# Scores of two heads issued alternately on the two 64-row halves of the array, in a one-core network of six blocks

## The chip, the cores and the metric

The kernel runs on one core of a Trainium2 chip, in float32. The metric is the device time of one launch in microseconds, the median of several runs; the profile is one more execution, in which every instruction is recorded.

## What is computed

Two stacked networks run over one sequence of 512 tokens of width 1024: first an RG-LRU block with an MLP and a forgetting-attention block with an MLP; then, with 16 meta tokens put in front (528 tokens), an RWKV-7 block with a convolutional feed-forward and a stick-breaking attention block with one more. The change touches stick-breaking attention alone, 16 heads of dimension 64:

```python
scale = dh ** -0.5
key_pos = jnp.arange(lp)
def one_block(args):
    q_blk, blk = args
    z = jnp.einsum('bhqd,bhkd->bhqk', q_blk, k).astype(jnp.float32) * scale
    q_pos = blk * BLOCK + jnp.arange(BLOCK)
    valid = (key_pos[None, :] < q_pos[:, None]) & (key_pos[None, :] >= PAD)
    log_1m = jnp.where(valid, jax.nn.log_sigmoid(-z), 0.0)
    log_after = lax.cumsum(log_1m, axis=3, reverse=True) - log_1m
    w = jnp.where(valid, jnp.exp(jax.nn.log_sigmoid(z) + log_after), 0.0)
    return jnp.einsum('bhqk,bhkd->bhqd', w.astype(v.dtype), v)
```

## The kernel before

Each engine runs its own instruction stream, written out stage by stage; semaphores are the only order between engines. `stage_stick` (line 2568) makes queries, keys (Strassen-like products of seven, line 272) and values (line 1201), and then attends. Keys lie as `kT[128 rows, pair of heads, token]`: rows 0 to 63 are the even head of a pair, rows 64 to 127 the odd one. Queries lie as `q[128, pair, 2, token]`: for each head a whole column block with the other head's 64 rows zero, so that a score matmul contracts over all 128 rows. GpSimd zeroes `q` once (line 2899), and the helper `q_add` (line 2811) writes each product tile with two VectorE operations of 64 rows. Scores are stored transposed, keys down and queries across, in the blocks of the causal triangle only.

The work is cut into 32 units, two a head. Unit 2n (low, 416 columns) holds the queries 16 to 271 of head n in PSUM bank 4 or 5; unit 2n+1 (high, 928 columns) the rest, in the bank pair 0/1 or 2/3. For one unit:

- `scores(u)` on TensorE (matmuls of line 2658): 3 matmuls for a low unit, of 256, 144 and 16 columns, and 5 for a high one, of 256, 256, 256, 144 and 16. A float32 matmul stands in the trace as two weight loads and two matmul records, so 6 and 10 records.
- `masks(u)` on VectorE (line 2850): three small additions.
- `soft(u)` on ScalarE (lines 2758, 2760, 2762): Abs, Exp and Ln. Then `softplus(u)` on VectorE (line 2856), and for the high unit sums on GpSimd (lines 2911 to 2916).
- `triangle(u)` on TensorE (line 2678): suffix sums by a triangular matrix, added into the same bank.
- `weight(u)` on ScalarE (line 2777): Exp, which reads the bank for the last time; it counts up `w_s`.
- `values(f)` on TensorE (line 2707), once for a pair of heads: the two heads' matmuls alternate on the two 64-column halves of the array.

The order on TensorE, for head n: triangle(2n), scores(2n+3), triangle(2n+1), scores(2n+4), and for even n above 0 values(n/2 - 1). `scores(u)` waits until `w_s` is at least u - 3, so that the bank is free. ScalarE takes, strictly in order, weight(2n), soft(2n+3), weight(2n+1), soft(2n+4). VectorE takes masks(2n+3), softplus(2n+2), masks(2n+4), softplus(2n+3). The 16 meta queries of all heads go first, in one small set (lines 2712 to 2728, and bank 6).

Of the kernel before, what the change touches and what calls it, by code (L numbers as in the profile page):

```python
# [6 lines left out]
ALU = mybir.AluOpType  # L7
# [3 lines left out]
P = 128  # L11
D = 1024
KT = D // P
SEQ = 512
META = 16
TOK = SEQ + META
HEADS = 16
# [2549 lines left out]
def stage_stick(k):  # L2567
# [15 lines left out]
    KP = 5 * P  # L2583
    NL, NH = 416, 928
    at = KT * TOK
    q = k.work(at, KT, 2, TOK); at += KT * 2 * TOK
    kT = k.work(at, KT, KP); at += KT * KP
    v = k.work(at, 5, D); at += 5 * D
    o = k.work(at, KT, TOK); at += KT * TOK
# [16 lines left out]
    zl = [k.bank[4], k.bank[5]]  # L2606
    zh = [k.pp[i].rearrange("p a b -> p (a b)") for i in range(2)]
    zeroed = k.sem("sb_zeroed")
    minus_s = k.sem("sb_minus_made")
    q_sums, k_sums, o_sums = (weight_steps(k, 2) for _ in range(3))  # L2610
    q_in, k_in, o_in = (input_steps(k, 4) for _ in range(3))
# [17 lines left out]
    def zcols(u):  # L2629
        n, high = u // 2, u % 2  # L2630
        return zh[n % 2][:, 0:NH] if high else zl[n % 2][:, 0:NL]
# [5 lines left out]
    def pe(e):  # L2637
        def ready(base, sem, parts):
            def f(i, kk):
                if i in (ONE, TWO):  # L2640
                    if sem is not None:
                        e.wait_ge(sem, base + 2 * kk + i + 1)
                else:
                    if i in NEEDS:
                        parts.wait(e, NEEDS[i])
            return f

        product_seven(e, k, "sb_q", X, S, T[:3], hw, ready(hb, k.h_ready, q_in), q_sums)
        product_seven(e, k, "sb_k", kvn, S, T, hw, ready(0, k.kvn_ready, k_in), k_sums)
        turn_roots(e, k, "sb_roots", spans)  # L2650
        product_tokens(e, k, "sb_v", lambda kt, a, b: kvn[:, kt, a:b], lambda kt: None)
        for g in range(last_tile - NB, last_tile):
            was_read(e, k, g)
        e.wait_ge(minus_s, 3)
        e.wait_ge(zeroed, 3)

        def score(n, z, c, b, t0, t1, start=False):
            return e.matmul(z[:, c:c + t1 - t0], kT[:, n // 2, b * P:(b + 1) * P], q[:, n // 2, n % 2, t0:t1], start=start,  # L2658
                            stop=False, skip_group_check=True)

        def scores(u):
            n, high = u // 2, u % 2
            if u >= 4:
                e.wait_ge(w_s, u - 3)
            z = zcols(u)
            if high:
                score(n, z, 0, 0, 272, TOK, True)
                score(n, z, 256, 1, 272, TOK)
                score(n, z, 512, 2, 272, TOK, True)
                score(n, z, 768, 3, 384, TOK)  # L2670
                score(n, z, 912, 4, 512, TOK).then_inc(z_s, 1)
            else:
                score(n, z, 0, 0, 16, 272, True)
                score(n, z, 256, 1, 128, 272)
                score(n, z, 400, 2, 256, 272).then_inc(z_s, 1)

        def less(z, c, m, t):
            return e.matmul(z[:, c:c + t.shape[1]], m, t, start=False, stop=True, skip_group_check=True)  # L2678

        def triangle(u):  # L2680
            n, high = u // 2, u % 2
            e.wait_ge(sp_s, u + 1)
            z, s = zcols(u), span(sp[:, :, :], 2 * (n % 2) + high)
            if high:
                less(z, 0, ntri[:, :], s[:, 0:512])
                less(z, 512, ntri[:, :], s[:, 512:NH])
                less(z, 624, nones[:, :], s[:, 768:912])
                less(z, 752, nones[:, :], s[:, 912:928])
                less(z, 896, nones[:, :], s[:, 912:928])
                e.wait_ge(carry_s, n + 1)  # L2690
                less(z, 256, nones[:, :], carry[:, n % 2, 1, :])
                less(z, 0, nones[:, :], carry[:, n % 2, 0, :]).then_inc(tri_s, 1)
            else:
                less(z, 0, ntri[:, :], s)
                less(z, 112, nones[:, :], s[:, 256:400])
                less(z, 240, nones[:, :], s[:, 400:416])
                less(z, 384, nones[:, :], s[:, 400:416]).then_inc(tri_s, 1)

        def values(f):
            e.wait_ge(w_s, 4 * f + 4)  # L2700
            e.wait_ge(o_s, 1 if f == 1 else max(f, 1))
            for i, (b, c0, c1, o0) in enumerate(((0, 0, 256, 0), (1, 256, 400, 112), (2, 400, 416, 240), (0, 416, 672, 256),
                                                 (1, 672, 928, 256), (2, 928, 1184, 256), (3, 1184, 1328, 368),
                                                 (4, 1328, 1344, 496))):
                for p in range(2):
                    h = 2 * f + p
                    mm = e.matmul(k.bank[6 + f % 2][p * HD:(p + 1) * HD, o0:o0 + c1 - c0], v[:, b, h * HD:(h + 1) * HD],  # L2707
                                  w[:, h % 3, c0:c1], start=i == 0, stop=i == 7, skip_group_check=True)
            mm.then_inc(o_full, 1)

        for h in range(HEADS):
            e.matmul(k.bank[6][0:META, h * META:(h + 1) * META], kT[:, h // 2, 0:META], q[:, h // 2, h % 2, 0:META],
                     start=h == 0, stop=False, skip_group_check=True)
        e.matmul(k.bank[6][0:META, 0:2 * P].rearrange("p (h t) -> p h t", t=META), k.ident[0:META, 0:META],
                 k.mask_lt[0:META, 0:META].rearrange("p (h t) -> p h t", h=1).to_broadcast([META, HEADS, META]),
                 start=False, stop=False, skip_group_check=True).then_inc(zm_s, 1)
        for u in range(3):
            scores(u)
        e.wait_ge(zm_s, 2)
        e.matmul(k.bank[6][0:META, 0:2 * P], ntri[0:META, 0:META], sM[0:META, :], start=False, stop=True,  # L2720
                 skip_group_check=True).then_inc(trim_s, 1)
        for n in range(HEADS):
            triangle(2 * n)
            if n == 0:
                e.wait_ge(wm_s, 1)
                for h in range(HEADS):
                    r = h % 2 * HD
                    mm = e.matmul(k.bank[7][r:r + HD, h // 2 * META:(h // 2 + 1) * META], v[0:META, 0, h * HD:(h + 1) * HD],
                                  wM[0:META, h * META:(h + 1) * META], start=True, stop=True)
                mm.then_inc(o_full, 1)  # L2730
            if n + 1 < HEADS:
                scores(2 * n + 3)
            triangle(2 * n + 1)
            if n + 2 < HEADS:
                scores(2 * n + 4)
            if n and n % 2 == 0:
                values(n // 2 - 1)
        values(KT - 1)
        e.wait_ge(o_s, KT + 1)
        product_seven(e, k, "sb_out", o, So, To, hw, ready(0, None, o_in), o_sums)  # L2740

    def act(e):
# [7 lines left out]
        was_read(e, k, seventh(k, "sb_q", 1, THREE))  # L2750
        for n in range(2):
            keep_first(e, k, "sb_k", n, ta, hw)
        e.wait_ge(zeroed, 3)
        was_read(e, k, B["sb_roots"])
        read_tokens(k, "sb_v", e, "act", v, k.small[:, 50:55])

# [38 lines left out]
            keep_first(e, k, "sb_out", n, ta, hw)  # L2795

    def dve(e):
        e.wait_ge(zeroed, 1)

        def q_add(n):  # L2800
            def add(e, quarter, w, y, op, g):
                f, cols = pair_tile(quarter, n), slice(quarter[1] * hw, (quarter[1] + 1) * hw)
                ins = e.tensor_tensor(product_, w, y, op)
                if g is None:
                    link(e, k, ins)
                else:
                    freed(k, g, ins)
                    was_read(e, k, g)
                for h in range(2):
                    r = slice(h * HD, (h + 1) * HD)  # L2810
                    link(e, k, e.scalar_tensor_tensor(q[r, f:f + 2, h, cols], product_[r, :, :], HD ** -0.5,
                                                      by_token(k, quarter, hw)[r, :, :], ALU.mult, ALU.mult))
            return add

        def k_add(n):
# [19 lines left out]
        for part in range(2):  # L2835
            weight_sums(e, k, "sb_k", 0, S, k_sums, part)
        k_inputs((3,))
        e.wait_ge(zeroed, 3)
        combine(e, k, "sb_k", 0, ta, ua, hw, k_add(0), middle=lambda e: weight_sums(e, k, "sb_k", 1, S, k_sums, 0))
        weight_sums(e, k, "sb_k", 1, S, k_sums, 1)  # L2840
        combine(e, k, "sb_k", 1, ta, ua, hw, k_add(1))
# [2 lines left out]
        read_tokens(k, "sb_v", e, "dve", v, k.small[:, 50:55])  # L2844

        def masks(u):
            e.wait_ge(z_s, u + 1)
            for c, m0, m1 in ((512, 16, P), (768, 0, P), (912, 0, 16)) if u % 2 else ((0, 16, P), (256, 0, P), (400, 0, 16)):
                z = zcols(u)[:, c:c + m1 - m0]
                e.tensor_tensor(z, z, k.mask_lt[:, m0:m1], ALU.add).then_inc(masked_s, 1)  # L2850
# [45 lines left out]
    def pool(e):  # L2896
        for g in before:
            was_read(e, k, g)
        e.memset(q, 0.0).then_inc(zeroed, 1)
        e.memset(kT[:, :, TOK:KP], 0.0).then_inc(zeroed, 1)  # L2900
        e.memset(v[:, 4, :], 0.0).then_inc(zeroed, 1)
        e.memset(nones, -1.0).then_inc(minus_s, 1)
# [173 lines left out]
```

## Time and profile before

| | us |
|---|---|
| median of 3 runs | 3097.01 (3094.31 to 3097.84) |
| the profiled execution | 3099.01 |
| span of its trace | 3096.8 |

| engine | busy us (share of the span) |
|---|---|
| PE, matmuls | 2999.5 (97%) |
| PEld, weight loads | 2550.5 (82%) |
| DVE | 1796.2 (58%) |
| ACT | 650.6 (21%) |
| POOL | 412.7 (13%) |

The chain that ended last lies on PE for 90% of the span. The units of attention take about 145 us, from 2465 to 2610. The heading for TensorE's granted clock in the tables of windows is PEclk: 1.00 is 2.4 GHz, 0.50 is 1.2 GHz. PE in a row is the matmul itself and PEld its weight load; on a timeline the start of the first weight load of a block is where the block begins, and the distance to the next block's is what the block takes.

### The profile page before, as it was taken

What the parts mean: (1) busy time and instruction counts of PE and PEld (TensorE: products, weight loads), DVE (VectorE), ACT (ScalarE), POOL (GpSimd) and SP (SyncE); (2) the same over time, 40 slices, a digit from 0 to 9 for tenths busy, and PEclk for the clock granted to TensorE, in tenths of its full rate; (3) what the DMA queues carried; (4) which work ended last, traced back from release to release, by engine and by line L of the source; (5) the groups of instructions that cost most, each with busy time, mean ns of one, the idle gap of its engine ahead of it and who ended that gap; (6) DMA issues with size and microseconds to landing.
All of it is one profiled execution on the core that took longest, in us unless ns stands there. A gap on an engine that the chain in (4) does not pass through costs nothing.

```text
span 3096.8 us, 42240 instructions
## 1 busy us (share of the span) xinstructions
PE 2999.5 (97%) x18070; PEld 2550.5 (82%) x18070; DVE 1796.2 (58%) x2345; ACT 650.6 (21%) x1186; POOL 412.7 (13%) x390
## 2 busy tenths in 40 slices
PE   6989999999999999989989999999999999999998
PEld 5878888888778888878778878888888777888887
DVE  4656645455566653532566667887555134888754
ACT  1311100021431100002336531211010164111201
POOL 2112210120001210020023300111110011111101
PEclk9999999999999999999999999999999999999999
DMA  4222231322102223121100022223222100222320
GB/s 121 68 65 85 82 108 56 96 69 69 41 28 82 82 82 109 55 82 43 61 1 4 4 91 82 82 82 102 75 82 82 55 1 25 67 91 90 102 75 28
DMA packets 207574, 209.48 MB, mean 68 GB/s; under 512 B 8997, under 2 KB 206333, under 8 KB 207389
## 3 DMA queue, kind: packets, MB, share of 16 engines
q1 hardware_dynamic: 207356, 206.76, 20.9%
q8 instruction: 143, 2.34, 0.3%
q14 instruction: 43, 0.34, 0.0%
q10 hardware_dynamic: 32, 0.03, 0.0%
HBM read 204.65 MB, written 2.10 MB: 67 GB/s over the span
## 4 chain that ended last, share of the span: by engine, by line
PE 90%; DVE 5%; ACT 2%; issue 1%; POOL 1%; SPq 1%; DMA 0%; POOLq 0%; DVEq 0%; ACTq 0%
PE pp L272 57%; PE pp L149 15%; PE pp L1201 4%; PE pp L2678 2%; PE pp L2658 1%; PE pp L1966 1%; PE pp L1313 1%; PE pp L1949 1%; PE pp L1625 1%; DVE arena L348 1%; PE pp L1921 1%; PE pp L2707 1%; PE pp L1336 1%; PE pp L2329 1%; DVE rs L823 1%
## 5 line engine op out<-in xcount | busy, mean ns | idle before, releaser
L272 PE MATMUL pp<-arena 128*128 128x264 f32 (+1 forms) x8400 | 1853.3, 383 | 10.5 <-DVE arena L329 6.8
L272 PEld LDWEIGHTS pp<-arena 128*128 128x128 f32 x8400 | 1594.8, 190 | 267.7 <-DVE arena L329 8.8
L149 PE MATMUL pp<-arena 128*128 128x256 f32 (+5 forms) x2144 | 480.4, 384 | 9.7 <-DVE arena L1047 8.0
L149 PEld LDWEIGHTS pp<-arena 128*128 128x128 f32 (+4 forms) x2144 | 398.3, 187 | 88.0 <-issue 14.5
L832 POOL TENSOR_TENSOR sq<-sq 128x512 f32<-128x512 f32 (+1 forms) x48 | 80.6, 1679 | 751.0 <-ACT sq L812 747.7
L360 ACT COPY arena<-pp 128x528 f32<-128x528 f32 (+1 forms) x60 | 34.9, 582 | 612.8 <-PE pp L272 545.4
L348 DVE TENSOR_TENSOR arena<-arena 128x256 f32<-128x256 f32 (+5 forms) x176 | 152.7, 890 | 6.1 <-POOL arena L2559 2.4
L2485 ACT ACTIVATE arena<-arena,par 128x528 f32<-128x528 f32 x88 | 68.1, 821 | 385.8 <-DVE arena L2516 385.8
L2559 POOL TENSOR_TENSOR arena<-arena 128x528 f32<-128x528 f32 x44 | 72.1, 1638 | 494.5 <-DVE arena L2528 494.5
L1201 PE MATMUL pp<-arena 128*128 128x256 f32 (+1 forms) x576 | 125.8, 380 | 0.0
L1171 POOL TENSOR_TENSOR arena<-arena 128x1024 f32<-128x1024 f32 x32 | 83.4, 2608 | 316.4 <-ACT arena L1119 273.2
L380 DVE TENSOR_TENSOR arena<-arena,pp 128x528 f32<-128x528 f32 (+1 forms) x60 | 41.8, 697 | 142.7 <-PE pp L272 140.9
L1201 PEld LDWEIGHTS pp<-arena 128*128 128x128 f32 (+1 forms) x576 | 102.8, 180 | 22.2 <-issue 2.6
L321 DVE TENSOR_TENSOR arena<-arena 128x1024 f32<-128x1024 f32 (+2 forms) x60 | 115.5, 1925 | 5.4 <-DVE arena L316 0.5
L2510 DVE TENSOR_TENSOR arena<-arena,pp 128x528 f32<-128x528 f32 x88 | 61.6, 700 | 92.8 <-PE pp L272 92.7
L316 DVE TENSOR_TENSOR arena<-arena 128x1024 f32<-128x1024 f32 (+2 forms) x60 | 90.5, 1508 | 18.2 <-DMA arena<-in_ffn_down_dram 16.7
L1132 DVE TENSOR_TENSOR arena<-arena,pp 128x512 f32<-128x512 f32 x64 | 43.8, 684 | 93.3 <-PE pp L272 93.2
L812 ACT ACTIVATE sq<-x 128x512 f32<-128x512 f32 (+1 forms) x64 | 37.9, 632 | 282.7 <-DVE x L911 175.9
L326 DVE TENSOR_TENSOR arena<-arena 128x1024 f32<-128x1024 f32 (+2 forms) x60 | 94.3, 1571 | 1.2
L911 DVE TENSOR_TENSOR x<-x,pp 128x528 f32<-128x528 f32 (+1 forms) x40 | 28.0, 701 | 111.0 <-PE pp L272 110.4
L329 DVE TENSOR_TENSOR arena<-arena 128x1024 f32<-128x1024 f32 (+2 forms) x60 | 92.2, 1538 | 0.0
L920 DVE TENSOR_TENSOR arena<-arena,pp 128x512 f32<-128x512 f32 x32 | 22.0, 687 | 117.7 <-PE pp L272 117.7
(290 smaller groups left out, 2900.6 us busy)
## 6 DMA issues: line engine op xcount, KB each, us to landing
arena<-in_mlp_w_dram SPq DMA_DIRECT2D x64, 1024.0 KB, 5.5
arena<-in_ffn_up_dram SPq DMA_DIRECT2D x44, 1024.0 KB, 5.1
arena<-in_ffn_down_dram SPq DMA_DIRECT2D x16, 1408.0 KB, 7.3
arena<-in_fox_w_in_dram SPq DMA_DIRECT2D x12, 1024.0 KB, 5.3
arena<-in_lru_w_in_dram SPq DMA_DIRECT2D x8, 1024.0 KB, 7.0
arena<-in_lru_w_out_dram SPq DMA_DIRECT2D x4, 1024.0 KB, 5.2
arena<-in_fox_w_out_dram SPq DMA_DIRECT2D x4, 1024.0 KB, 5.3
arena<-in_rw_wk_dram SPq DMA_DIRECT2D x4, 1024.0 KB, 7.6
```

What stands on the lines that cost most here:

```text
L149: mm = pe.matmul(bank[0:m, h, 0:r.shape[1]], slot[0:kp, kk, j * P:j * P + m], r, start=kt == 0, stop=kt == nk - 1)
L272: return pe.matmul(k.pp[seventh(k, name, n, i) % NB][:, j, 0:hw], stationary[i][:, kk, j * P:(j + 1) * P], moving[i][:, kk, :], start=kk = ...
L316: dve.tensor_tensor(a21, a11, a21, ALU.subtract).then_inc(summed.sem, 1)
L321: dve.tensor_tensor(s2, a22, a21, ALU.subtract).then_inc(summed.sem, 1)
L326: dve.tensor_tensor(s4, a12, s2, ALU.subtract).then_inc(summed.sem, 1)
L329: dve.tensor_tensor(a11 if s1 is None else s1, s2, a11, ALU.add).then_inc(summed.sem, 1)
L348: dve.tensor_tensor(o, x, y, op).then_inc(parts.sem, 1)
L832: e.tensor_tensor(k.sq[:, 2, 0:W], k.sq[:, 2, 0:W], k.sq[:, f % 2, 0:W], ALU.add).then_inc(k.sq_added, 1)
L1171: e.tensor_tensor(pairs(p), pairs(p), pairs(p), ALU.mult).then_inc(squared, 1)
L1201: mm = pe.matmul(k.pp[g % NB][0:b - a, j % 2, 0:GW], stationary(kt, a, b), k.ring[:, u % RING, kt, 0:GW], start=kt == 0, stop=kt == KT - 1)
L2485: e.activation(cv[:, i, :], ub[:, i, 0:TOK], ACT.Identity, scale=pcol(k, f"ffn_w{l}0", f), bias=pcol(k, f"ffn_b{l}", f)).then_inc(tap, 1)
L2559: e.tensor_tensor(hid[:, 2 * n + j, :], cv[:, slot(n, True, j), :], cv[:, slot(n, False, j), :], ALU.mult).then_inc(hid_s, 1)
```

## The change

Queries are stored like the keys, without zeros (`q[128, pair, token]`). A score matmul takes the 64 rows of its head, so even heads use the upper half of the array and odd ones the lower half. In the loop, scores(2n+3), a high unit of head n+1, and scores(2n+4), a low unit of head n+2 and so of the other half, are issued together and alternately by `two_scores`, between triangle(2n) and triangle(2n+1), and values(n/2 - 1) moves in front of them. The joint wait is `w_s` at least 2n+1, which is weight(2n). The high units count up a semaphore of their own. The meta scores are issued in two sets of eight heads, each followed by a wait for its own end. The zeroing of `q` goes, and `q_add` writes with one operation of 128 rows.

```diff
-    q = k.work(at, KT, 2, TOK); at += KT * 2 * TOK
+    q = k.work(at, KT, TOK); at += KT * 2 * TOK
...
+        LOW = ((0, 0, 16, 272), (256, 1, 128, 272), (400, 2, 256, 272))
+        HIGH = ((0, 0, 272, TOK), (256, 1, 272, TOK), (512, 2, 272, TOK), (768, 3, 384, TOK), (912, 4, 512, TOK))
+
+        def score(u, i):
+            n, parts = u // 2, HIGH if u % 2 else LOW
+            c, b, t0, t1 = parts[i]
+            r = slice(n % 2 * HD, (n % 2 + 1) * HD)
+            mm = e.matmul(zcols(u)[:, c:c + t1 - t0], kT[r, n // 2, b * P:(b + 1) * P], q[r, n // 2, t0:t1],
+                          start=c % 512 == 0, stop=False, skip_group_check=True)
+            if i == len(parts) - 1:
+                mm.then_inc(zh_s if u % 2 else z_s, 1)
...
+        def two_scores(u):
+
+            e.wait_ge(w_s, u - 2)
+            score(u, 0)
+            score(u + 1, 0)
+            score(u, 1)
+            score(u, 2)
+            score(u + 1, 1)
+            score(u, 3)
+            score(u + 1, 2)
+            score(u, 4)
...
-        for h in range(HEADS):
-            e.matmul(k.bank[6][0:META, h * META:(h + 1) * META], kT[:, h // 2, 0:META], q[:, h // 2, h % 2, 0:META],
-                     start=h == 0, stop=False, skip_group_check=True)
+        for p in range(2):
+            r = slice(p * HD, (p + 1) * HD)
+            for h in range(p, HEADS, 2):
+                mm = e.matmul(k.bank[6][0:META, h * META:(h + 1) * META], kT[r, h // 2, 0:META], q[r, h // 2, 0:META],
+                              start=h == 0, stop=False, skip_group_check=True)
+            mm.then_inc(rows_s, 1)
+            e.wait_ge(rows_s, p + 1)
...
-            if n + 1 < HEADS:
+            if n and n % 2 == 0:
+                values(n // 2 - 1)
+            if n + 2 < HEADS:
+                two_scores(2 * n + 3)
+            elif n + 1 < HEADS:
+                e.wait_ge(w_s, 2 * n)
                 scores(2 * n + 3)
             triangle(2 * n + 1)
-            if n + 2 < HEADS:
-                scores(2 * n + 4)
-            if n and n % 2 == 0:
-                values(n // 2 - 1)
...
-                for h in range(2):
-                    r = slice(h * HD, (h + 1) * HD)
-                    link(e, k, e.scalar_tensor_tensor(q[r, f:f + 2, h, cols], product_[r, :, :], HD ** -0.5,
-                                                      by_token(k, quarter, hw)[r, :, :], ALU.mult, ALU.mult))
+                link(e, k, e.scalar_tensor_tensor(q[:, f:f + 2, cols], product_, HD ** -0.5, by_token(k, quarter, hw),
+                                                  ALU.mult, ALU.mult))
...
-            e.wait_ge(z_s, u + 1)
+            e.wait_ge(zh_s if u % 2 else z_s, u // 2 + 1)
...
-        e.memset(q, 0.0).then_inc(zeroed, 1)
```

## Rows read from the trace of the kernel before

**Rows 1.** Table of windows, a stretch of two heads: start:end us, then busy us.

```profile
2499.00:2516.00 17.00, 17.00 (x112) 13.52 (x110) 5.97 (x18) 11.63 (x17) 3.36 (x8) 1.00 0.01 1
```

**Rows 2.** Groups by line, 2499.9 to 2516.9: busy us, mean ns | idle before, releaser.

```profile
L2678 PE MATMUL pp<-arena 128*128 128x16 f32 (+4 forms) x44 | 9.8, 368 | 0.0
L2758 ACT ACTIVATE arena<-pp 128x928 f32<-128x928 f32 (+1 forms) x4 | 2.9, 732 | 3.3 <-DVE pp L2850 3.3
L2777 ACT ACTIVATE arena<-pp 128x416 f32<-128x416 f32 (+1 forms) x4 | 2.9, 717 | 1.8 <-PE pp L2678 1.8
```

**Rows 3.** Timeline of weight loads (start us, us taken): where each block begins.

```profile
2496.32 1.08 PEld L2658 LDWEIGHTS pp<-arena 128*128 128x128 f32 x6
2497.43 2.53 PEld L2707 LDWEIGHTS pp<-arena 128*64 128x64 f32 x32
2499.99 0.30 PEld L2678 LDWEIGHTS pp<-arena 128*128 128x128 f32 x2
2501.38 1.84 PEld L2658 LDWEIGHTS pp<-arena 128*128 128x128 f32 x10
2503.14 0.30 PEld L2678 LDWEIGHTS pp<-arena 128*128 128x128 f32 x2
2506.15 1.08 PEld L2658 LDWEIGHTS pp<-arena 128*128 128x128 f32 x6
2507.15 0.30 PEld L2678 LDWEIGHTS pp<-arena 128*128 128x128 f32 x2
```

**Rows 4.** Timeline of the other engines beside one high block of scores.

```profile
2501.41 1.92 PE L2658 MATMUL pp<-arena 128*128 128x256 f32 x10
2501.59 0.52 ACT L2777 ACTIVATE arena<-pp 128x416 f32<-128x416 f32 x1 [1.77 <-PE pp L2678]
2503.36 0.56 DVE L2850 TENSOR_TENSOR pp<-pp,mask_lt 128x112 f32<-128x112 f32 x3 [2.55 <-PE pp L2658]
2503.95 0.94 ACT L2758 ACTIVATE arena<-pp 128x928 f32<-128x928 f32 x1 [1.84 <-DVE pp L2850]
2506.82 0.93 ACT L2777 ACTIVATE arena<-pp 128x928 f32<-128x928 f32 x1
2507.97 0.52 ACT L2758 ACTIVATE arena<-pp 128x416 f32<-128x416 f32 x1 [0.22 <-DVE pp L2850]
2509.55 0.50 ACT L2777 ACTIVATE arena<-pp 128x416 f32<-128x416 f32 x1
```

**Rows 5.** Timeline in the RWKV stage: 16 records that alternate between 64-row halves.

```profile
1654.69 1.16 PE L1921 MATMUL pp<-arena 64*128 64x128 f32 x16 [0.46 <-ACT arena L2195]
```

**Rows 6.** Timeline of PE where it had been idle: start, us taken, [idle before].

```profile
2473.67 1.89 PE L2728 MATMUL pp<-arena 16*64 16x16 f32 x32 [1.87 <-ACT arena L2785]
2475.49 3.65 PE L2658 MATMUL pp<-arena 128*128 128x256 f32 x10
...
2648.30 2.08 PE L272 MATMUL pp<-arena 128*128 128x264 f32 x7 [2.08 <-DVE arena L329]
...
1614.28 0.94 PE L1921 MATMUL pp<-arena 64*128 64x128 f32 x12 [1.55 <-ACT arena L2189]
...
3081.36 1.13 PE L743 MATMUL pp<-sq,ones 128*128 128x264 f32 x4 [3.05 <-POOL sq L832]
```

**Rows 7.** Windows after those idle times; the third number from the end is PEclk.

```profile
2475.50:2478.90 3.40, 3.40 (x12) 2.86 (x10) 0.29 (x1) 0.00 (x0) 0.00 (x0) 0.50 0.00 0
2649.80:2653.10 3.30, 3.30 (x9) 2.58 (x8) 0.41 (x1) 0.00 (x0) 0.00 (x0) 0.50 0.00 0
1614.30:1617.70 3.40, 3.40 (x68) 3.09 (x70) 1.97 (x4) 1.47 (x4) 0.00 (x0) 1.00 0.02 7
3081.40:3084.80 3.40, 3.40 (x23) 3.09 (x24) 0.65 (x1) 0.94 (x2) 0.00 (x0) 1.00 0.00 0
```

**Rows 8.** Timeline of the start of the stage, three engines.

```profile
2293.10 7.14 POOL L2899 MEMSET arena<- 128x8448 f32 x1
2302.49 3.45 DVE L823 RECIPROCAL rs<-rs 128x528 f32<-128x528 f32 x1
2306.71 1.44 DVE L2811 SCALAR_TENSOR_TENSOR arena<-arena,rs 64x528 f32<-64x528 f32 x2
2306.73 38.55 PE L272 MATMUL pp<-arena 128*128 128x264 f32 x172 [0.46 <-DVE arena L2803]
```

**Rows 9.** Timeline of PE at the meta scores.

```profile
2463.94 0.95 PE L2712 MATMUL pp<-arena 128*16 128x16 f32 x32 [0.88 <-DVE arena L1223]
```

More of the change, by code:

```diff
@@ L2608, in stage_stick @@
     zeroed = k.sem("sb_zeroed")
+    zh_s = k.sem("sb_later_scores")
+    rows_s = k.sem("sb_meta_rows")
     minus_s = k.sem("sb_minus_made")
@@ L2654, in pe @@
         e.wait_ge(minus_s, 3)
[L2655 to L2659, printed above, removed]
-        def scores(u):
[L2662 to L2675, printed above, removed]
+        e.wait_ge(zeroed, 2)
+        LOW = ((0, 0, 16, 272), (256, 1, 128, 272), (400, 2, 256, 272))
[8 more added lines that the diff above has]
+                mm.then_inc(zh_s if u % 2 else z_s, 1)
+        def scores(u):
+            for i in range(5 if u % 2 else 3):
+                score(u, i)
+        def two_scores(u):
[8 more added lines that the diff above has]
+            score(u, 4)
         def less(z, c, m, t):
@@ L2752, in act @@
             keep_first(e, k, "sb_k", n, ta, hw)
-        e.wait_ge(zeroed, 3)
+        e.wait_ge(zeroed, 2)
         was_read(e, k, B["sb_roots"])
@@ L2797, in dve @@
     def dve(e):
-        e.wait_ge(zeroed, 1)
         def q_add(n):
@@ L2837, in dve @@
         k_inputs((3,))
-        e.wait_ge(zeroed, 3)
+        e.wait_ge(zeroed, 2)
         combine(e, k, "sb_k", 0, ta, ua, hw, k_add(0), middle=lambda e: weight_sums(e, k, "sb_k", 1, S, k_sums, 0))
```

## The prediction

> **What bounds the kernel now.** I read the page first (PE 97% busy, the chain on PE), then the stretch that the change touches. The table of windows shows PE busy for all of 17.00 us in a stretch of two heads and ACT for 11.63 [rows 1]. The groups by line say the same from the other side: PE never waits before a triangle, while ACT waits 3.3 us for masks and 1.8 us for triangles [rows 2]. So attention is bound by TensorE's issue, and the question is whether it stays so. The starts of weight loads give the blocks [rows 3]: high scores 2501.38 to 2503.14 = 1.76 us, high triangle to 2506.15 = 3.01, low scores to 2507.15 = 1.00, low triangle 2499.99 to 2501.38 = 1.39, values 2497.43 to 2499.99 = 2.56, once for two heads. Two heads cost 2 x (1.76 + 3.01 + 1.00 + 1.39) + 2.56 = 16.9 us, with what the array loses at changes of form 17.0. The other engines' chain of one iteration is on the timeline [rows 4] and is used below.
>
> **The paired scores on PE.** Removed: 1.76 + 1.00 = 2.76 us a head. Added: eight alternated matmuls on the two halves. The trace before has no pair of unequal length, so I bound it. Above: no overlap, 2.76. Below: half, 1.38, which the lengths (928 against 416 columns) can't reach, since the high unit alone is 1.76 on its half. The nearest row has alternated 64-row halves: 16 records in 1.16 us, of which the last takes 0.27, so 0.06 us a record of 128 columns [rows 5]; the block of high scores spends 1.76 / 10 = 0.18 on a record of mostly 256 columns [rows 3], so the halves clearly run side by side. I take 1.76 plus 0.1 for the first load, which nothing covers. A change of form costs another 0.1: six records of low scores take 1.11 us when values follow (2496.32 to 2497.43) and 1.00 when a triangle follows [rows 3]. From its start to the triangle's start the pair is then 1.95 us. PE's own work falls by 0.8 us a head, 11 us over the 14 pairs, if PE stays the bound.
>
> The Trainium skill's page TensorEngine Tiling (Array Packing), section Overview, gives up to 2x for a contraction of 64 rows or fewer. By it the pair would be 1.38 us and the forecast some 5 us lower; the trace's row for equal lengths agrees with a doubling, but here the lengths differ.
>
> **The new wait.** The pair needs bank 4 or 5 of head n free, so it waits for weight(2n), which ScalarE can start only once triangle(2n), the block just before it on PE, has ended. Before, scores(2n+3) stood there, whose wait was long met, and covered this. Behind the wait on PE stand the pair and triangle(2n+1); behind those, through the masks, stands ScalarE. That closes a loop, one turn per head: pair, masks, soft(2n+3), weight(2n+1), soft(2n+4), weight(2n+2), next pair. Its length, with the pair's start as 0 [rows 4]: last record ends at 2.0 (1.75 to its start, 0.26 for itself); masks and their semaphores 0.62 (2501.41 + 1.92 = 2503.33 to 2503.95), at 2.65; soft of the high unit 2.87 (2503.95 to 2506.82), at 5.5; weight 0.93 and 0.03, at 6.5; soft of the low unit 1.58 (2507.97 to 2509.55), at 8.05; weight 0.50 and 0.05 for the semaphore, at **8.6 us**. Of this ScalarE is busy for all but the pair and its masks, with no slack to recover.
>
> PE in the same turn: pair 1.95, high triangle 3.0, low triangle 1.4, so at 6.4 it reaches the wait. In odd iterations it then idles to 8.6. In even ones values (2.56 and two changes of form) fill the hole and overrun it: 6.4 + 0.1 + 2.56 + 0.1 = **9.2 us**. Two heads cost 8.6 + 9.2 = 17.8 against 17.0. From the first pair to the 14th there are 7 odd and 6 even turns: 7 x 8.6 + 6 x 9.2 = 115.4, against 13 x 7.16 + 6 x 2.66 = 109.0 before: +6.4. The first block of scores runs at half clock before (3.65 us for 10 records [rows 6]) and I take it that the first pair does too, so that cancels.
>
> **Meta scores.** 32 records take 0.95 us [rows 9]. Two sets of 16 cost as much, plus twice the wait for their own end: a last record of 0.2 to 0.3, a semaphore and a load. Between 0.2 and 0.8 us; I take 0.55, in full, because masks, ScalarE and PE all stand behind it. The tail, from the last pair on, has the same blocks less one low unit's scores, while its last high unit waits longer for ScalarE: -0.3. Sum so far 6.4 + 0.55 - 0.3 = +6.6.
>
> **The clock.** The idle time of PE in each of the 7 odd turns is 8.6 less 6.4 and the 0.3 of the last record: 1.9 to 2.0 us. Before, after 1.87 us of idling and small matmuls the granted clock was 0.50, that is 1.2 GHz, and after 2.08 us too; after 1.55 us it stayed at 1.00, as it once did after 3.05 us [rows 6, 7]. So a hole of this size usually costs the clock, not always. Price from the same place: the ten records of high scores took 3.65 us at 0.50 and 1.92 at 1.00 [rows 4, 6], so 1.7 us; I take 1.5, since the stretch at 0.50 can begin inside the hole. It falls on the pair or on triangle(2n+1), both of which stand on the loop. I take 5 falls of 7: +7.5 us. Bounds: none, 0; all seven, each with twice the length, 21.
>
> **What is hidden.** The memset of q (7.14 us on POOL, 2293.10 to 2300.24) ends before VectorE is done with its reciprocal at 2305.94, and PE's only wait there is for the bank that the following addition reads [rows 8]: 0. `q_add` has 8 calls, each losing one of two operations of 0.72 us, 5.8 us of VectorE; PE runs on without a wait for 38.55 us beside them [rows 8]: 0, at most 0.1.
>
> **The sum.** The profiled execution took 3099.0 (span 3096.8 and 2.2 around it); +6.6 + 7.5 gives 3113.1. It lies 2.0 above the median of the runs, so the forecast for the median is **3111**.
>
> **Rivals.**
> (a) The loop binds, the clock holds or falls once: 3097.0 + 6.6 = 3103.6, up to 3105. For it: one row of 3.05 us without a fall, and the holes are near the limit. Against: 1.87 and 2.08.
> (b) The halves don't overlap in float32 at these widths, or the alternation is lost at unequal lengths: the pair costs 2.85 instead of 1.86 on the loop, 14 x 1.0 more: 3125 with falls, 3117 without. Against: rows 5.
> (c) Falls last longer than one block, or catch two blocks: 3118 to 3125.
> (d) The other side. The wait for weight(2n) is met before PE reaches it and PE stays the bound: its 11 us come back, 3086 to 3088. It decides at one point: ScalarE's turn, pair and masks included, would have to be under PE's 7.7 us (7.0 in blocks, half a values block, less 0.8 and the form changes), and it is 8.6 by durations that scarcely vary. That would need a ScalarE operation to be 15% shorter, or masks that overlap it, which nothing shows.
> (e) Some middle: the pair shorter than I take it (down to 1.4 us, 14 x 0.4 = -5.6) and no falls, 3098; within 0.2%.
>
> The same page's section Tiling Modes says that changing the mode drains the array. By that rule alone each turn has more drains than before; the trace's price for one, 0.1 us, is in the turn already.
>
> **How the numbers follow.** Forecast 0.55 (own range 3106 to 3117); (a) 0.20; (b) 0.08; (c) 0.07; (d) 0.05; (e) 0.05. A measurement of this kernel can tell about 0.2%, 6.2 us, from no change. Slower by more, over 3103.2: forecast, (b), (c) and somewhat over half of (a), 0.82. Within: the rest of (a) and (e), 0.13. Faster: (d), 0.05. The range 3101 to 3124 leaves out (d), (e) and the end of (b).
>
> **What will show it.** Right: L2707 and the pair's line wait for ACT L2777 seven times, about 2 us each; the starts of the pairs lie 8.6 and 9.2 us apart, more where PEclk is 0.50; the pair of 16 records takes 1.9 to 2.1 us; ACT has no wait before low soft units; PEclk shows 0.50 in some windows between 2480 and 2600; the products of queries are as long as before. Wrong: PE busy throughout attention (then d), a pair near 2.8 us (b), or PEclk 1.00 throughout (a).

## Result, and the profile after

| | us |
|---|---|
| before, median | 3097.01 (3092.84 to 3097.84, 5 runs) |
| changed, median | 3108.02 (3104.81 to 3114.16, 5 runs) |
| ratio | 1.0042, 95% interval 1.0031 to 1.0053 |
| changed, the profiled execution | 3114.16, span 3112.4 |

The change makes the kernel slower by 11 us. The profiled execution is the slowest of the five, so its trace shows more of the loss (14.7 us within attention, from the meta scores to the last block of values) than a usual run has. Groups by line over attention, 2465 to 2620 (busy us, mean ns | idle before, releaser); they answer to [rows 2]:

```profile
L2687 PE MATMUL pp<-arena 128*128 128x16 f32 (+4 forms) x352 | 83.1, 391 | 0.4 <-DVE arena L2867 0.4
L2665 PE MATMUL pp<-arena 64*128 64x256 f32 (+2 forms) x256 | 38.8, 379 | 12.8 <-ACT arena L2791 12.8
L2772 ACT ACTIVATE arena<-pp 128x416 f32<-128x416 f32 (+2 forms) x33 | 23.6, 715 | 63.2 <-DVE pp L2861 52.0 <-PE pp L2727 11.3
L2791 ACT ACTIVATE arena<-pp 128x416 f32<-128x416 f32 (+1 forms) x32 | 22.9, 715 | 9.1 <-PE pp L2687 9.1
```

L2665 is the score matmul, L2687 the triangle, L2716 the values, L2791 weight(u), L2772 the first step of soft(u), L2861 the masks. The scores now idle 12.8 us for weight(2n), seven times 1.7 to 1.85. The timeline of PE over one even and one odd turn (start us, us taken, [idle before]), which answers to [rows 3]:

```profile
2553.02 2.63 PE L2716 MATMUL pp<-arena 128*64 128x256 f32 x32
2555.58 1.93 PE L2665 MATMUL pp<-arena 64*128 64x256 f32 x16
2557.44 4.67 PE L2687 MATMUL pp<-arena 128*128 128x512 f32 x22
2563.97 1.93 PE L2665 MATMUL pp<-arena 64*128 64x256 f32 x16 [1.85 <-ACT arena L2791]
2565.83 4.67 PE L2687 MATMUL pp<-arena 128*128 128x512 f32 x22
2570.43 2.63 PE L2716 MATMUL pp<-arena 128*64 128x256 f32 x32
2572.99 1.93 PE L2665 MATMUL pp<-arena 64*128 64x256 f32 x16
```

Pairs start at 2555.58, 2563.97 and 2572.99: turns of 8.39 and 9.02 us, 17.41 for two heads against 17.0 [rows 1]. A pair takes 1.86 us (2563.97 to 2565.83), where the two units took 2.76. ScalarE in the same odd turn, to be read beside [rows 4]:

```profile
2563.41 0.50 ACT L2791 ACTIVATE arena<-pp 128x416 f32<-128x416 f32 x1
2566.53 0.94 ACT L2772 ACTIVATE arena<-pp 128x928 f32<-128x928 f32 x1 [2.62 <-DVE pp L2861]
2569.40 0.92 ACT L2791 ACTIVATE arena<-pp 128x928 f32<-128x928 f32 x1
2570.22 0.51 ACT L2772 ACTIVATE arena<-pp 128x416 f32<-128x416 f32 x1
2571.80 0.50 ACT L2791 ACTIVATE arena<-pp 128x416 f32<-128x416 f32 x1
```

weight(2n) ends at 2563.91, the pair starts at 2563.97; from there ScalarE waits only for the pair and its masks. Last, the head of attention on PE, and windows (the third number from the end is PEclk), which answer to [rows 6, 7]:

```profile
2462.91 1.17 PE L2723 MATMUL pp<-arena 64*16 64x16 f32 x32 [0.87 <-DVE arena L1223]
2464.89 6.43 PE L2665 MATMUL pp<-arena 64*128 64x256 f32 x22
2472.46 2.90 PE L2687 MATMUL pp<-arena 128*128 128x416 f32 x8 [0.17 <-DVE arena L2867]
2477.59 3.65 PE L2665 MATMUL pp<-arena 64*128 64x256 f32 x16
```
```profile
2464.40:2471.20 6.80, 6.80 (x24) 5.47 (x22) 1.43 (x7) 3.09 (x7) 0.00 (x0) 0.50 0.32 109
2471.20:2478.00 6.80, 6.22 (x45) 4.40 (x47) 2.47 (x7) 4.79 (x8) 1.67 (x4) 0.50 0.00 0
2478.00:2484.80 6.80, 6.80 (x22) 4.65 (x21) 1.52 (x8) 2.87 (x3) 0.00 (x0) 0.50 0.00 1
2508.80:2512.20 3.40, 3.40 (x6) 1.66 (x7) 1.46 (x7) 2.80 (x3) 0.00 (x0) 0.51 0.03 5
```

TensorE's granted clock falls just behind the meta scores, at 2464.4, and stays at 1.2 GHz for 20.4 us; it falls again behind some of the seven waits (called holes below), as at 2508.8. Before, the first three units of scores ran at full clock, and half clock came only behind the first triangle, from 2472.2 to 2479.0. In a row of windows the length of the stretch comes first and PE's busy time next.

Where the time lies in this execution, between marks that both kernels have:

| stretch | before | changed | difference |
|---|---|---|---|
| meta scores to first unit's scores | 1.41 | 1.98 | +0.6 |
| first scores to first triangle | 4.88 | 7.57 | +2.7 |
| first triangle to first pair (before: unit 3) | 5.26 | 5.13 | -0.1 |
| 13 turns, first to 14th | 110.84 | 121.19 | +10.4 |
| last turns, to the last values | 20.6 | 21.9 | +1.3 |

Thirteen turns at full clock are 7 x 8.39 + 6 x 9.02 = 112.8. The other 8.4 us are half clock: 3.4 in the first turn (11.78 instead of 8.39 us), 1.7, and 3.3 (two turns of 10.7 and 12.3 instead of 9.02); one more fall, 1.7, lies in the last turns. Before, 1.8 of its 110.84 were half clock.

### The profile page after: what moved, and what is told of

Read it like the earlier page. It is cut to its first block, busy times and chain, and to the rows that moved or that the text cites. A ratio compares the mean times of both kernels' runs of the same rounds, so it can differ in the third digit from the quotient of the medians.

```text
span 3112.4 us, 42230 instructions
## 1 busy us (share of the span) xinstructions
PE 3005.1 (97%) x18070; PEld 2551.7 (82%) x18070; DVE 1790.1 (58%) x2337; ACT 648.2 (21%) x1186; POOL 405.8 (13%) x389
## 4 chain that ended last, share of the span: by engine, by line
PE 90%; DVE 6%; ACT 2%; issue 1%; SPq 1%; POOL 0%; DMA 0%; POOLq 0%; DVEq 0%; ACTq 0%
PE pp L272 57%; PE pp L149 14%; PE pp L1201 4%; PE pp L2687 2%; PE pp L1966 1%; PE pp L2665 1%; PE pp L1313 1%; PE pp L1949 1%; PE pp L1625 1%; DVE arena L348 1%; PE pp L1921 1%; PE pp L2716 1%; PE pp L1336 1%; PE pp L2329 1%; DVE rs L823 1%
## 5 line engine op out<-in xcount | busy, mean ns | idle before, releaser
L1132 DVE TENSOR_TENSOR arena<-arena,pp 128x512 f32<-128x512 f32 x64 | 43.8, 684 | 93.3 <-PE pp L272 93.3
L2528 DVE SCALAR_TENSOR_TENSOR arena<-arena,par 128x528 f32<-128x528 f32 x88 | 88.3, 1003 | 3.1
```

The source lines that it names most:

```text
L2528: e.scalar_tensor_tensor(o, ub[:, i, 2:TOK + 2], pcol(k, f"ffn_w{l}2", f), o, ALU.mult, ALU.add).then_inc(conv, 1)
```

## Experiments

### The layout without the pairs

```diff
-            if n and n % 2 == 0:
-                values(n // 2 - 1)
-            if n + 2 < HEADS:
-                two_scores(2 * n + 3)
-            elif n + 1 < HEADS:
-                e.wait_ge(w_s, 2 * n)
+            if n + 1 < HEADS:
+                if n:
+                    e.wait_ge(w_s, 2 * n)
                 scores(2 * n + 3)
             triangle(2 * n + 1)
+            if n + 2 < HEADS:
+                e.wait_ge(w_s, 2 * n + 1)
+                scores(2 * n + 4)
+            if n and n % 2 == 0:
+                values(n // 2 - 1)
```

> The changed kernel's storage of queries and its 64-row score matmuls, with the old order on TensorE: high scores between the triangles, low scores behind, values last, nothing alternated. Theory (the loop through weight(2n), and the clock in its holes, cost the 11 us): both are gone, what stays is the longer set of meta scores, 0.6 us, and perhaps a longer stretch at half clock at the start: 3097 to 3101, PE without idle time before L2687 and the scores. Rival (the layout itself costs: 64-row matmuls and their changes of form): most of the 11 us stays, 3105 or more.

Measured: 3106.76 us, ratio 1.0035 (1.0023 to 1.0047). My theory missed it: the layout without any loop is as slow as the change. The loads on its timeline show part of the reason (other rows left out):

```profile
2502.39 1.83 PEld L2665 LDWEIGHTS pp<-arena 64*128 64x128 f32 x10
2504.25 0.30 PEld L2687 LDWEIGHTS pp<-arena 128*128 128x128 f32 x2
...
2507.56 0.97 PEld L2665 LDWEIGHTS pp<-arena 64*128 64x128 f32 x6 [0.33 <-issue]
2508.55 0.30 PEld L2687 LDWEIGHTS pp<-arena 128*128 128x128 f32 x2
2510.05 1.83 PEld L2665 LDWEIGHTS pp<-arena 64*128 64x128 f32 x10
```

High scores with the change of form behind them take 1.86 us, not 1.76; the low triangle 1.50 (2508.55 to 2510.05), not 1.39. High triangle and low scores together take 4.30 (2504.25 to 2508.55), not 4.01. PE has no wait there: a head costs 0.1 + 0.3 + 0.1 = 0.5 us more, with four changes of form. The 0.3 holds two of them, and the mark decides how they share it: by the starts of the loads it all lies behind the high triangle (2504.25 to 2507.56 is 3.31 us, for 3.01 before), but before, the low scores' first load began 0.21 us ahead of their first matmul, and here it doesn't. Two heads take 17.9 us, more than the changed kernel's 17.4. The start of attention is at half clock here too (PEclk 0.50 from 2466.3 to 2480). Attention takes 151.0 us in the trace, 8.0 more than before.

### The pair in turn, not alternated

```diff
             e.wait_ge(w_s, u - 2)
-            score(u, 0)
-            score(u + 1, 0)
...
-            score(u, 4)
+            scores(u)
+            scores(u + 1)
```

> The changed kernel, but the two units of a pair are issued one after the other instead of alternately; wait and order are the same. Theory (the pair lies on the loop, and alternation overlaps the halves): the pair goes from 1.86 to about 2.8 us and each of 14 turns grows by as much: 3108 + 13 = 3121, 3117 to 3125. Rival (alternation brings nothing, or the pair isn't on the path that binds): 3108 within 2.

Measured: 3122.68 us, 1.0089 (1.0075 to 1.0103), 14.7 above the change.

```profile
2521.13 2.47 PE L2665 MATMUL pp<-arena 64*128 64x256 f32 x16
2523.53 4.67 PE L2681 MATMUL pp<-arena 128*128 128x512 f32 x22
2529.92 2.47 PE L2665 MATMUL pp<-arena 64*128 64x256 f32 x16 [1.72 <-ACT arena L2785]
```

The total is as expected and the way there isn't. The pair takes 2.40 us (2521.13 to 2523.53), not 2.8, so that some of it overlaps even in turn; two heads take 18.36 us, +0.95, which is 6 us over 13 turns. The rest is half clock, which the trace has five times in the loop. So alternation is worth about 0.5 us a turn at full clock, and the pair does lie on the path that binds.

### The holes filled

```diff
+            if n % 2 and n + 2 < HEADS:
+                f = (n - 1) // 2
+                e.wait_ge(o_s, max(f, 1))
+                for _ in range(4):
+                    e.matmul(k.bank[6 + f % 2][:, 0:256], nones[:, :], v[:, 0, 0:256], start=True, stop=True,
+                             skip_group_check=True)
             if n + 2 < HEADS:
                 two_scores(2 * n + 3)
```

> The changed kernel with four matmuls of 256 columns, whose result nobody reads, in front of the wait of every odd turn, where TensorE idles 1.85 us. They take 1.7 us and write an output bank that is free. Theory (the holes cost the clock on top of the loop): the granted clock stays at 1.00 from 2490 on, turns stay 8.4 and 9.0 us, 3 to 4 falls of 1.7 us vanish: 3102 to 3105. Rival (the loop alone makes the 11 us, the falls cost nothing): 3108 or, as the fillers can delay the pair, a little more.

Measured: 3106.94 us, 1.0035 (1.0022 to 1.0047); it was expected at 3102 to 3105, and against the change's 1.0042 the intervals overlap. The windows show full clock from 2505 on, where the changed kernel has 0.85:

```profile
2472.00:2485.00 13.00, 12.42 (x66) 8.81 (x65) 4.38 (x16) 6.97 (x10) 1.67 (x4) 0.50 0.00 1
2485.00:2505.00 20.00, 20.00 (x128) 15.74 (x127) 5.29 (x16) 11.91 (x18) 3.36 (x8) 0.96 0.00 1
2505.00:2530.00 25.00, 24.95 (x160) 19.23 (x159) 9.13 (x26) 16.16 (x24) 5.03 (x12) 1.00 0.01 2
```

Turns stay at 8.39 and 9.02 us, so the fillers delay nothing. Attention takes 151.1 us in this trace against 157.7 of the changed one and 143.0 before. The half clock in the head is still there, from 2466.2 on.

### The wait behind two high matmuls

```diff
-            e.wait_ge(w_s, u - 2)
+            if u > 3:
+                e.wait_ge(w_s, u - 3)
             score(u, 0)
-            score(u + 1, 0)
             score(u, 1)
+            e.wait_ge(w_s, u - 2)
+            score(u + 1, 0)
             score(u, 2)
             score(u + 1, 1)
             score(u, 3)
             score(u + 1, 2)
             score(u, 4)
```

> The changed kernel, but a pair starts with two high matmuls that wait only for what they need (w_s of u - 3), and the wait for weight(2n) stands behind them, before the low unit's first; the other six alternate. Theory (the wait for weight(2n) at the head of the pair closes the loop): the loop loses 0.8 us, odd turns go from 8.4 to about 7.6 us, even ones stay near 8.9 (values bind there), holes shrink below 1.4 us and cost the clock less often: 3098 to 3102. Rival (the pair is bound by something else, such as the masks or the place of values): 3106 or more.

Measured: 3097.88 us, 1.0008 (0.9999 to 1.0016): 10 us below the change.

```profile
2550.55 1.13 PE L2665 MATMUL pp<-arena 64*128 64x256 f32 x4
2552.47 1.07 PE L2665 MATMUL pp<-arena 64*128 64x256 f32 x12 [0.79 <-ACT arena L2793]
2553.47 4.67 PE L2689 MATMUL pp<-arena 128*128 128x512 f32 x22
2558.08 2.63 PE L2718 MATMUL pp<-arena 128*64 128x256 f32 x32
2560.64 1.93 PE L2665 MATMUL pp<-arena 64*128 64x256 f32 x16
2562.50 4.67 PE L2689 MATMUL pp<-arena 128*128 128x512 f32 x22
2567.10 0.70 PE L2665 MATMUL pp<-arena 64*128 64x256 f32 x2
```

Two heads take 16.55 us (2550.55 to 2567.10), 0.9 less, as worked out, and the hole has shrunk from 1.85 to 0.79 us; one fall is left in its loop. This shows the place of the wait as the cause of the slower turns. They give back 6 us over the loop; the rest of the 10 isn't taken apart, and half clock behind one hole instead of three is the likely part of it.

### Only the meta scores in two sets, in the kernel before

```diff
-        for h in range(HEADS):
-            e.matmul(k.bank[6][0:META, h * META:(h + 1) * META], kT[:, h // 2, 0:META], q[:, h // 2, h % 2, 0:META],
-                     start=h == 0, stop=False, skip_group_check=True)
+        for p in range(2):
+            r = slice(p * HD, (p + 1) * HD)
+            for h in range(p, HEADS, 2):
+                mm = e.matmul(k.bank[6][0:META, h * META:(h + 1) * META], kT[r, h // 2, 0:META], q[r, h // 2, h % 2, 0:META],
+                              start=h == 0, stop=False, skip_group_check=True)
+            mm.then_inc(rows_s, 1)
+            e.wait_ge(rows_s, p + 1)
```

> The kernel before with one part of the change alone: the meta scores in two sets of eight heads, each on its 64 rows and followed by a wait for its own end. Theory A (this part starts the half-clock stretch of 13.7 to 20.5 us that stood at the head of attention in all five traces with the two sets, against 6.8 us in the trace of before): PEclk 0.50 begins within 5 us of the meta scores and lasts over 10 us; the time is 3 to 5 us above before. Theory B (the early fall is chance, or comes from the 64-row scores of the first units): 0.3 to 0.8 us above before, the stretch as in before.

Measured: 3096.63 us, 1.0007 (0.9998 to 1.0016), no different from before, and attention 2.3 us longer in the trace.

```profile
2463.40:2470.20 6.80, 6.80 (x21) 5.37 (x20) 1.38 (x7) 3.04 (x7) 0.00 (x0) 0.50 0.33 113
2470.20:2477.00 6.80, 4.83 (x52) 3.76 (x51) 2.52 (x7) 4.84 (x8) 1.68 (x4) 1.00 0.00 1
```

Neither theory holds as put. The early fall comes with the two sets in this trace, but the clock is back at 2470.2, after 6.8 us, near the end of the same 22 records of scores on 128 rows that in the changed kernel, on 64 rows, leave it at 0.50 until 2484.8. (Here it falls once more, from 2477.1 to 2480.3.) This is one trace against one. Of the ten traces with 64-row scores and no fillers in the head, all have a half-clock stretch there; it begins 1.5 to 4.4 us after the first meta score, in some of them only among the scores, and lasts 13.7 to 20.5 us.

### The waits between the meta sets covered

```diff
+        e.matmul(k.bank[6][0:META, 0:2 * P].rearrange("p (h t) -> p h t", t=META), k.ident[0:META, 0:META],
+                 k.mask_lt[0:META, 0:META].rearrange("p (h t) -> p h t", h=1).to_broadcast([META, HEADS, META]),
+                 start=True, stop=False, skip_group_check=True)
         for p in range(2):
...
+            if p == 0:
+                mm.then_inc(rows_s, 1)
+                scores(0)
+                e.wait_ge(rows_s, 1)
+        mm.then_inc(zm_s, 1)
```

> The changed kernel, with its meta scores rearranged so that TensorE waits for nothing of its own: the mask first, then the even heads' set, then the low unit of head 0, then the odd heads' set. Theory A (the two waits and their thin matmuls bring the early half-clock stretch): it shrinks to under 10 us, the time falls from 3108 to 3103 to 3106. Theory B (the thin matmuls behind 0.9 us of idling bring it whatever the order): 3107 to 3109.

Measured: 3105.04 us, 1.0035 (1.0023 to 1.0046). The time lies where theory A put it, the clock doesn't: PEclk is 0.50 from 2460.0 to 2480.5, as long as before the edit, and attention takes 158.3 us against 157.7. So in this trace PE's waits for itself aren't what brings the fall; the 2 to 3 us are within what the runs scatter.

### Values cut in two, at the wrong place

```diff
+        def low_values(f):
+            e.wait_ge(w_s, 4 * f + 3)
+            e.wait_ge(o_s, 1 if f == 1 else max(f, 1))
+            part_values(f, 0, 3)
+
+        def values(f):
+            e.wait_ge(w_s, 4 * f + 4)
+            part_values(f, 3, 8).then_inc(o_full, 1)
...
             triangle(2 * n + 1)
+            if n % 2:
+                low_values(n // 2)
```

> The kernel with the late wait (two high matmuls in front of it, 3097.9 us), and the values of a pair of heads cut in two: the three low parts at the end of the odd turn, the five high ones in front of the even turn's pair. Theory (in the late-wait kernel odd turns take 7.5 us, 1.06 of them at the wait, even ones 9.0): 0.9 us of values fill the odd wait, even turns fall to 8.2, odd ones stay near 7.5: 15.8 against 16.5 us for two heads, 5 us less: 3092 to 3094. Rival (the filled wait delays the pair as much as the even turn gains): 3097 to 3099.

Measured: 3098.29 us, 1.0013 (1.0005 to 1.0022). A miss: the end of the odd turn and the front of the even one lie between the same two pairs, so the full turn stayed full, and the cut added changes of form: 16.86 us for two heads (2509.92 to 2526.78) instead of 16.55.

```profile
2509.92 1.93 PE L2665 MATMUL pp<-arena 64*128 64x256 f32 x16
...
2522.62 0.97 PE L2718 MATMUL pp<-arena 128*64 128x256 f32 x12
2523.53 1.56 PE L2689 MATMUL pp<-arena 128*128 128x416 f32 x8
2525.02 1.83 PE L2718 MATMUL pp<-arena 128*64 128x256 f32 x20
2526.78 1.56 PE L2665 MATMUL pp<-arena 64*128 64x256 f32 x12
```

With the rearranged meta scores added:

> Both edits: the late wait with the values cut in two, and the rearranged meta scores. If theory A of the meta scores holds, 2 to 4 us under the kernel with the late wait and the values cut in two alone: 3088 to 3091; if theory B holds, the same as that kernel within 1 us.

Measured: 3097.43 us, 1.0012 (1.0003 to 1.0021), the same as without them (3098.29, 1.0013): once more not the waits.

### The changed kernel again

> The changed kernel again, unedited, on the same chip as the three kernels below: 3106 to 3109, and its trace shows which half-clock stretches vary from one execution to the next. If the early stretch belongs to the change, it is over 13 us again; if it was chance, near 7. In the holes of the odd turns, any number from none to four falls.

Measured: 3110.09 us, 1.0041 (1.0029 to 1.0054). Half clock at the start of attention (its head) from 2466.5, among the first scores, for 17 us, and behind three of seven holes, again not always at the same ones. Attention took 157.7 us, as in the first trace.

### Every wait filled, in the head too

The matmuls in the holes are those shown above; the head's are these:

```diff
+        def busy(z, times, moving=v[:, 0, 0:256]):
+            for _ in range(times):
+                e.matmul(z[:, 0:256], nones[:, :], moving, start=True, stop=True, skip_group_check=True)
...
+        busy(k.pp[(last_tile - NB) % NB][:, 0, :], 2, kvn[:, 0, 0:256])
...
             mm.then_inc(rows_s, 1)
+            busy(k.bank[7], 1)
             e.wait_ge(rows_s, p + 1)
...
+        busy(k.bank[7], 1)
         e.wait_ge(zm_s, 2)
...
+                busy(k.bank[7], 3)
                 e.wait_ge(wm_s, 1)
```

> The changed kernel with unread matmuls of 256 columns wherever TensorE waits: four in each odd turn's hole, as in the kernel with the holes filled, and also two in front of the meta scores, one behind each of their sets, one in front of the first triangle and three behind it. Theory (half clock in the head, 17 to 20 us long, costs 4 us: 2.7 before the first triangle, 1.8 in the first pair's turn): no stretch at half clock between 2460 and 2600, and 3102 to 3104, which is what the slower turns alone cost. Rival (the clock isn't what is missing, or the fillers delay as much as they save): 3106 or more.

Measured: 3098.34 us, 1.0004 (0.9995 to 1.0013), beside the runs in which the change had 3110.09: 11.7 us less, by matmuls whose result nobody reads. That is 4 us below the range expected, so they bring more than I had worked out.

```profile
2460.00:2472.00 12.00, 11.78 (x86) 7.96 (x85) 3.46 (x13) 6.31 (x11) 0.00 (x0) 1.00 0.28 89
2472.00:2485.00 13.00, 12.40 (x88) 9.10 (x88) 3.47 (x10) 7.32 (x12) 3.35 (x8) 0.87 0.01 2
2485.00:2505.00 20.00, 19.97 (x132) 15.37 (x130) 7.25 (x24) 12.05 (x17) 3.35 (x8) 1.00 0.00 1
```

One stretch at half clock is left, from 2476.2 to 2479.5 (the 0.87); it costs 1.7 us, about as much as the 1.8 in the kernel before. Attention takes 146.7 us in its trace, 11.0 less than in the changed kernel's and 3.7 more than before: that remainder is the slower turns and the longer meta set.

### A faster version: values apart, and the head filled

In the kernel with the late wait, the first five parts of the values stay in front of the even turn's pair and the last three go behind its high triangle:

```diff
             if n and n % 2 == 0:
-                values(n // 2 - 1)
+                first_values(n // 2 - 1)
...
             triangle(2 * n + 1)
+            if n and n % 2 == 0:
+                last_values(n // 2 - 1)
```

> The late wait, and the values of two heads cut in two that lie in different turns: five parts in front of the even turn's pair, three behind its high triangle. In the earlier cut both pieces fell between the same two pairs, and two heads took 16.9 us instead of the 16.5 of the late wait alone. Theory: 0.9 us leaves the full turn and fits in the 1.06 us of waiting of the other: 15.7 us for two heads, 5 us less than the late wait's 3097.9: 3092 to 3094. Rival (that wait moves along, since weight(2n+2) is delayed too): 3097 to 3098.

Measured: 3094.43 us, 0.9996 (0.9988 to 1.0005), no different from before: 15.84 us for two heads (expected 15.7), with the head at half clock for 20.5 us. With the fillers of the head:

> The same kernel with unread matmuls in the waits of the head (not in turns): if half clock in the head costs 3 to 4 us there too, 3089 to 3091; if the fillers bring nothing, as the kernel without them.

Measured: 3088.24 us, 0.9976 (0.9967 to 0.9985): 7.9 us faster than before and 21.9 faster than the change, both beside it. One cycle of two heads:

```profile
2528.60 1.93 PE L2671 MATMUL pp<-arena 64*128 64x256 f32 x16
2530.46 4.67 PE L2695 MATMUL pp<-arena 128*128 128x512 f32 x22
2535.06 1.88 PE L2724 MATMUL pp<-arena 128*64 128x256 f32 x20
2536.87 1.93 PE L2671 MATMUL pp<-arena 64*128 64x256 f32 x16
2538.73 3.38 PE L2695 MATMUL pp<-arena 128*128 128x512 f32 x14
2542.04 0.97 PE L2724 MATMUL pp<-arena 128*64 128x256 f32 x12
2542.94 1.56 PE L2695 MATMUL pp<-arena 128*128 128x416 f32 x8
2544.44 0.91 PE L2671 MATMUL pp<-arena 64*128 64x256 f32 x3
```

No wait stands in front of a block in this stretch, and every pair costs 1.86 us. Here the TensorE time that the alternation saves is seen in full in the turns: 15.84 us for two heads, against 17.0 before and 16.55 with the late wait alone. The head's fillers are worth 6.2 us between the two medians and 4.4 in the traces of attention (140.8 and 136.3 us).

## Why the prediction was right, point by point

**The time.** Forecast 3111, measured 3108.0; for the profiled execution 3113.1 against 3114.2. The direction and the mechanism of the loop hold. That the number came so close is in part luck: the loop was booked 2.6 us too high and the head 4.3 too low.

**The loop.** Right, and shown by the late wait, which gives back 0.9 us for two heads. Its size was too large: turns of 8.6 and 9.2 us were 8.39 and 9.02. The steps: pair start to high soft 2.56 (2563.97 to 2566.53) for 2.65, since the pair is 1.86 and not 1.95; high soft to low soft 3.69 (2566.53 to 2570.22) for 3.83, since ScalarE starts the next operation before the row of the last one ends. The even turn is 1.86 for the pair, 4.60 for the triangles and 2.56 for the values; the blocks of the prediction add up to 9.11, which it carried as 9.2. Thirteen turns give 112.8 - 109.0 = +3.8 us, where I booked +6.4.

**The paired scores.** From the pair's start to the triangle's it takes 1.86 us, where I had 1.76 + 0.1 for a first load + 0.1 for the change of form. Only one of the two 0.1 is there, and it is the change: the old order on 64 rows has the same 1.86 for high scores alone. So the low unit costs nothing beside the high one. Four changes a head cost 0.5 us in that order, 0.13 each, near my price; they are what makes its two heads 0.9 us longer.

**The clock in the holes.** The mechanism holds: the holes are 1.85 us (I said 1.9 to 2.0), and behind some of them PEclk is 0.50. My five falls at 1.5 us were wrong in number and in price, and the two errors offset each other: it is three of seven in each of the two traces, but a fall costs 1.7 us when it is short and 3.3 when it is long, so that the traces have 6.7 and about 8 us where I booked 7.5.

**The clock in the head.** This is the step that failed: "I take it that the first pair does too, so that cancels". The pair itself does cancel (3.65 us, as the high scores before), but half clock was not confined to it. Before, the first three units and the triangles of the first turn ran at full clock; now the whole head is at 1.2 GHz for 17 to 20 us. That costs 2.7 us before the first triangle and 3.4 - 1.8 = 1.6 in the first turn, 4.3 together, where the prediction has no term, and filling the head's waits takes 4.4 us off the traces. It begins at the meta sets or up to 4 us behind them; I had priced their length (+0.55, measured +0.6) and no effect on the clock.

**The sum, corrected**, for the traced execution: turns 3.8, meta set 0.6, head at half clock 4.3, falls behind the holes 6.7, and -0.7 for the tail and the rest: 14.7. On medians, the fillers everywhere take back 11.7 us; the 2.2 that remain over before are within the interval.

**What is hidden.** Right: POOL no longer zeroes q, and PE's wait at the stage's start is 0.46 us as before.

**The rivals.** (b) is out: alternated halves overlap. (d) is out for this order. (a) happened in neither trace of the change, though its fastest untraced runs, 3103.4 and 3104.8 us, have (a)'s time. (c) is in part what happened, in the head. (e) is out, since the pair takes 1.86 us (and its step from 1.86 to 1.4 is 14 x 0.46 = 6.4 us, not 5.6).

**Open.** The fillers in the holes alone moved the median by only 1 us, though they removed 6.6 us from one trace against another, and adding the head's took off more than the 4.4 of the traces. Those two kernels ran on different occasions and chips, the traced runs of both are the slowest of their series, and how often a usual, untraced run falls wasn't measured. Why 64-row scores don't bring the clock back where 128-row ones do isn't shown. Nor were the head's fillers tried in the kernel before, whose head has 1.8 us of half clock of its own; so how much of the 7.9 us a kernel needs the new order for stays open; without the fillers it is 1.7 us below before, which is within the interval.

## What to carry to other kernels

Before a wait is hoisted or joined, write down the loop it closes, across all in-order engines, and compare its length with the bound engine's turn: here 0.7 us of TensorE work was saved per turn, and TensorE waits 1.85 us in every second one. A semaphore wait belongs in front of the first instruction that needs it, even in the middle of an interleaved pair. Work split into thin or half-height matmuls should be watched for the clock of what follows, too: it was half at the head of attention in ten traces of ten. Unread matmuls in the unavoidable waits are a cheap way to find out.

## What was not expected of the hardware

- Score matmuls on 64 rows kept TensorE "busy" for all of 6.8 us and the granted clock stayed at 0.50; with the same 22 records on 128 rows it was back at 1.00 after 6.8 us. One trace of each shows it.
- Changes between 128-row and 64-row blocks cost 0.5 us for four of them: 0.10 behind high scores, 0.11 behind a low triangle, 0.29 for the two around low scores.
- Two units issued in turn on opposite halves already overlap in part: 2.40 us, against 2.85 for the same two blocks apart on 64 rows (1.86 and 0.99 in the old order) and 1.86 alternated.
- The Trainium skill's page TensorEngine Tiling (Array Packing), section Overview, gives up to 2x for 64 rows: with 928 against 416 columns the pair gives 2.76 / 1.86 = 1.5x. The Trainium skill's same page, section Tiling Modes, says that changing the mode drains the array; the 0.5 us a head above agrees.
